# Odd weight units of a hybrid encoder block loaded from ScalarE's queue instead of SP's

## The chip, the cores and the metric

The kernel runs on one core of a Trainium2 chip. The metric is the device time of one execution in microseconds (us); of several runs the median is given. Span is the time from the first to the last profiled instruction of an execution.

## The reference, cut to what matters

One layer over 512 tokens of 2048 features, all in float32:

```python
a = rmsnorm(h, norm_mix_g)
z = a @ w_in                       # conv GLU input | q | k | v | two gates
y_conv = silu(layernorm(causal_conv31(glu(zc)))) @ w_conv_out
y_attn = banded_attention(zq, zk, zv, sinks) @ w_attn_out
h = h + (sigmoid(g_conv) * y_conv + sigmoid(g_attn) * y_attn) @ w_out
xn = rmsnorm(h, norm_ffn_g)
q = xn @ peer_w_q                  # 8 heads, two half keys each
idx, gates = product_key_top16(q, sub_keys)      # 128 expert rows per token
act = gelu(sum(u_tab[idx] * xn, -1)) * softmax(gates)
h = h + sum(act[..., None] * v_tab[idx], -2)
return rmsnorm(h, final_norm_g)
```

## The kernel before

The 512 tokens are four blocks of 128. A dense part (everything up to the choice of experts) runs twice: for group 1 (block 0) and then for group 2 (blocks 1 to 3, 384 tokens in one pass). The expert part takes the blocks one after the other: for each, 128 rows of `peer_u` and then 128 rows of `peer_v` per token.

**Weights.** Each dense part reads 106 weight units: 1 MB each, 1024 rows of 256 floats, so rows of 1 KB. Unit n lands in slot n % 4 of `raw` (NW = 4). All 212 loads are issued by the SP queue in the order of use: before unit n it waits until unit n - 4 was used (`unit_done`), then issues the load (L1309). TensorE waits for `w_loaded` of the slot ahead of each unit (in `unit`, and in `out_rows` for `w_out`). Within a dense part the units are: 0, 1 for k and v; 2 to 9 for q; 10 to 25 for the GLU, between which the attention is worked in; 26 to 49 and 50 to 73 for the two branches, in each of which two units of a gate take turns with one unit of a branch projection (`MIX_ORDER`); 74 to 89 for `w_out`; 90 to 105 for `peer_w_q`. Unit n of group 2 is 106 + n.

**Expert rows.** GpSimd issues one indirect DMA per chosen row number n: 128 tokens' rows of 8 KB, 1 MB in all, into one of seven slots of `ring` (L1281), as soon as the slot is free. VectorE consumes a slot with one instruction: L690 for a `peer_u` row, L697 and L701 for a `peer_v` row. Block 0's 256 rows are worked into VectorE's program between group 2's dense instructions, by a plan made when the program is written (`until`, `step_rows`, 2.48 us a row and 10.4 us a unit of group 2); the order is then fixed. Blocks 1 to 3 follow after the dense parts.

**ScalarE** copies or squashes most of what TensorE leaves in PSUM: L1159 (k, v), L1171 (q), L1180 (GLU gates), L1204 (branch gates, which also wait for `mix_done`, an older product of VectorE), L1229 (expert queries). TensorE's next use of a PSUM bank waits for that.

**SP** also carries, in its order among the weights: the first block of x, the small parameters, `norm_ffn_g` and the sub keys (after unit 4), the other x blocks, and for group 2 a reload of 3 MB of x (L1324), `norm_ffn_g` and the keys again.

The instructions that the change stands among are these.

Of the kernel before, what the change touches and what calls it, by code (L numbers as in the profile page):

```python
# [15 lines left out]
P = 128  # L16
# [21 lines left out]
NW = 4  # L38
# [112 lines left out]
def build(nc, x, norm_mix_g, w_in, conv_dw_w, conv_dw_b, conv_ln_g, conv_ln_b, w_conv_out, attn_sinks,  # L151
          w_attn_out, w_out, norm_ffn_g, peer_w_q, peer_sub_keys, peer_u, peer_v, final_norm_g, out):
    ctx = ExitStack()
    with ctx:
# [128 lines left out]

        def on_pe(m, n):
            return m > 0 and n % VP == VP - 1

        block = ctx.enter_context(nc.Block())

# [779 lines left out]

        @block.scalar
        def _(act):  # L1070
            def squares(m, src, junk, acc, done):
                act.activation(junk, src, ACT.Square, accum_out=acc).then_inc(done, 1)

# [82 lines left out]
            def dense(g):  # L1156
                for b in range(2):
                    act.wait_ge(*ready[("kv", g.n, b)])
                    act.activation(g.kvT[:, b, :], PS[:, b, 0:g.t], ACT.Copy).then_inc(free[b], 1)  # L1159
                for j in range(4):  # L1160
                    if j == 1:
                        for kv in range(NKV):
                            act.wait_ge(*ready[("kdup", g.n, kv)])
                            act.activation(kT[:, kv, g.t0:g.t0 + g.t], PS[:, 2 + kv, 0:g.t], ACT.Copy).then_inc(free[2 + kv], 1)
                    if j == 2:
                        act.wait_ge(*ready[("vtok", g.n)])
                        act.activation(vtok[:, g.blocks[0]:g.blocks[-1] + 1, :],
                                       PS[:, 2, 0:g.t].rearrange("p (m d) -> p m d", d=P), ACT.Copy).then_inc(free[2], 1)
                    for b in range(2):
                        act.wait_ge(*ready[("q", g.n, j, b)])  # L1170
                        act.activation(g.qT[:, 2 * j + b, :], PS[:, b, 0:g.t], ACT.Copy, scale=HD ** -0.5).then_inc(free[b], 1)  # L1171
                at(g, "q")
                for w in range(visits_of(g)):
                    u, part = divmod(w, g.visits)
                    if u < 16 and u % 4 == 1 and (part + 1) % (g.visits // 2) == 0:
                        b = (part + 1) // (g.visits // 2) - 1
                        if u // 4:
                            act.wait_ge(glu_done, CC * g.n + 2 * (u // 4 - 1) + b + 1)
                        act.wait_ge(*ready[("gate", g.n, u // 4, b)])
                        act.activation(g.glusig[:, b, :], PS[:, b, 0:g.t], ACT.Sigmoid).then_inc(free[b], 1)  # L1180
                    i, r = divmod(w, PER_V)
                    if r == QK_V + 3 and i < 4 * g.nb:
                        exps(g, i)
                    said = visit(g, w)
                    if said is not None and said[0] == "pt":
                        pt_copy(g, said[1])
                    if said is not None and said[0] == "pv":
                        if g.n and said[1] == 0:
                            act.wait_ge(xn_ready, 1)
                        o_copy(g, said[1])  # L1190
                    at(g, "glu", w)
                for branch in range(2):
                    for what, it in MIX_ORDER:
                        if what == "gate":
                            if branch and it < 2:
                                layer_norm(g, it + 1)
                            done = 32 * g.n + 16 * branch + 2 * (it - 2)
                            if it >= 2:
                                act.wait_ge(mix_done, done + 2)
                            elif branch:  # L1200
                                act.wait_ge(mix_done, 32 * g.n + 16)
                            for b in range(2):
                                act.wait_ge(*ready[("gate", g.n, branch, it, b)])
                                act.activation(g.sig[:, it % 2 * 2 + b, :], PS[:, b, 0:g.t], ACT.Sigmoid).then_inc(free[b], 1)  # L1204
                        elif branch and g.n == 0 and it == 3:
                            input_T(g2)
                        at(g, "mix", branch, what, it)
                for og in range(D // UC):
                    at(g, "out", og)
                evacuate_T(g, "xnT", g.xnT, g2T)  # L1210
                at(g, "xnT")
                for j in range(4):
                    act.wait_ge(*ready[("keys", g.n, j)])
                    act.activation(g.skT[:, 4 * j:4 * j + 4, :], PS[:, j, :].rearrange("p (i n) -> p i n", i=4),  # L1214
                                   ACT.Copy).then_inc(free[j], 1)
                for bi, m in enumerate(g.blocks):
                    for half in range(2):
                        c = g.stat(12)[0] + 2 * bi + half
                        if bi or half:
                            act.wait_ge(h_squared, 2 * m + half)  # L1220
                        squares(m, g.h[:, bi, half * (D // 2):(half + 1) * (D // 2)], g.hjunk, stat[:, c:c + 1], h_squared)
                root(g, 18, 3 + g.n)
                at(g, "stats")
                for it in range(PH):
                    for b in range(2):
                        act.wait_ge(*ready[("pq", g.n, it, b)])
                        if it >= 2:
                            act.wait_ge(*ready[("scores", g.n, it - 2, b)])
                        act.activation(g.qchunk[:, it % 2 * 2 + b, :], PS[:, b, 0:g.t], ACT.Copy).then_inc(free[b], 1)  # L1229
                    at(g, "pq", it)  # L1230

            def diagonals(m):
                act.wait_ge(hact_ready, m + 1)
# [7 lines left out]
            def final_norm(m):  # L1241
# [4 lines left out]
                act.wait_ge(fin_ms, m + 1)  # L1246
                act.activation(stat[:, c + 2:c + 3], stat[:, c + 1:c + 2], ACT.Sqrt).then_inc(fin_std, 1)

            input_T(g1)
            dense(g1)  # L1250
            dense(g2)
# [32 lines left out]
        @block.sync  # L1284
        def _(sp):
            xt = x[0].rearrange("(m p) n -> p m n", p=P)
            weights = {"w_in": w_in[0], "w_attn_out": w_attn_out[0], "w_conv_out": w_conv_out[0], "w_out": w_out[0],
                       "peer_w_q": peer_w_q[0]}
            sp.dma_start(H0[:, :], xt[:, 0, :]).then_inc(x_loaded[0], 16)
            rows = [norm_mix_g[0].rearrange("(k p) -> k p", p=P), conv_dw_b[0].rearrange("(k p) -> k p", p=P),  # L1290
                    conv_ln_g[0].rearrange("(k p) -> k p", p=P), conv_ln_b[0].rearrange("(k p) -> k p", p=P),
# [9 lines left out]
            sp.dma_start(sinks[:, :], attn_sinks[0:1, :].to_broadcast([P, NQ])).then_inc(consts_loaded, 16)  # L1301

            def unit(n):
                what, k0, c0 = unit_source(n % UNITS)
                s = n % NW
                if n >= NW:
                    sp.wait_ge(unit_done, n - NW + 1)
                view = weights[what][k0 * P:(k0 + UK) * P, :].rearrange("(k p) n -> p k n", p=P)
                sp.dma_start(raw[:, s, :, :], view[:, :, c0:c0 + UC]).then_inc(w_loaded[s], 16)  # L1309

            keys = peer_sub_keys[0].rearrange("h s n d -> n (h s) d")
            for n in range(2 * UNITS):
# [47 lines left out]
```

## Time and profile before

| | |
|---|---|
| median of 3 runs | 3669.88 us (3669.75 to 3671.27) |
| the profiled execution | 3671.65 us, span 3669.9 us |
| TensorE busy | 2170.4 us (59%) |
| VectorE busy | 2809.8 us (77%) |
| ScalarE busy | 266.3 us (7%) |
| moved by DMA | 1314.54 MB, of it 1073.81 MB expert rows (queue q0), 239.25 MB on SP's queue (q1) |
| mean granted TensorE clock | 0.785 of full speed |

The stretch up to about 460 us is group 1's dense part, from there to about 1770 us group 2's with block 0's expert rows beside it, and the rest is the expert part of blocks 1 to 3. The profiled execution is 1.8 us above the median. In the profile's rows a name such as `raw<-in_w_in` is the tile written and the tensor read; `<-` behind idle time names what ended it.

### The profile page before, as it was taken

The numbers are of one execution on the slowest core, as the hardware profiler recorded it, in microseconds if no ns is written. First come the engines' busy times: TensorE is split into PE (matmuls) and PEld (weight loads), VectorE is DVE, ScalarE is ACT, GpSimd is POOL, SyncE is SP. The second block draws the span as 40 slices with busy tenths as digits, with TensorE's granted clock in tenths as the row PEclk, the third lists the DMA queues.
The fourth block names the chain that finished last, engine by engine and source line by source line (L and its number), as shares of the span: only waits on it lengthen the run. The fifth ranks groups of instructions, "written<-read, shape, count | busy, mean of one in ns | idle before, by whom it ended". The sixth has DMA issues, their size and how long they took to land.

```text
span 3669.9 us, 23325 instructions
## 1 busy us (share of the span) xinstructions
PE 2170.4 (59%) x8363; PEld 1372.9 (37%) x8363; DVE 2809.8 (77%) x3528; ACT 266.3 (7%) x597; POOL 972.2 (26%) x1032
## 2 busy tenths in 40 slices
PE   8989988999999688899000265500026550003565
PEld 8988855655555357765000022200012220001221
DVE  2711394678987858766999988899998889998776
ACT  2120101320020000010000000000000000000000
POOL 0000031011222323200333333333333334333332
PEclk9999999999999898999555577755557775556777
DMA  8887896558889999952799999999999999999998
GB/s 284 270 297 241 277 393 257 173 206 294 301 311 407 417 360 416 398 210 69 323 428 427 427 427 428 427 411 427 427 418 427 427 427 416 427 427 428 427 427 342
DMA packets 371602, 1314.54 MB, mean 358 GB/s; under 512 B 20208, under 2 KB 237600, under 8 KB 238624
## 3 DMA queue, kind: packets, MB, share of 16 engines
q0 software_dynamic: 147456, 1073.81, 70.3%
q1 hardware_dynamic: 224032, 239.25, 19.8%
q8 instruction: 66, 1.08, 0.1%
q14 instruction: 48, 0.39, 0.0%
HBM read 1308.79 MB, written 4.19 MB: 358 GB/s over the span
## 4 chain that ended last, share of the span: by engine, by line
PE 45%; DMA 36%; DVE 14%; issue 2%; POOL 1%; ACT 1%; another core or an unknown queue 1%; DVEq 0%; POOLq 0%; SPq 0%; ACTq 0%
PE PS L326 33%; DMA ring<-in_peer_u,idx 17%; DMA ring<-in_peer_v,idx 14%; DVE ring L690 8%; PE PS L543 6%; PE PS L465 4%; DVE PS L701 3%; DMA raw<-in_w_out 2%; DMA raw<-in_w_in 1%; POOL ring L1281 1%; DMA B<-in_x 1%; PE PS L309 1%; DMA raw<-in_peer_w_q 0%; PE PS L368 0%
## 5 line engine op out<-in xcount | busy, mean ns | idle before, releaser
L543 PE MATMUL PS<-ring,O 128*128 128x512 f32 x768 | 557.7, 893 | 1359.8 <-DMA ring<-in_peer_v,idx 1359.8
L690 DVE SCALAR_TENSOR_TENSOR ring<-ring,PS 128x2048 f32<-128x2048 f32 x512 | 1160.5, 2285 | 52.1 <-DMA ring<-in_peer_u,idx 32.7
L701 DVE SCALAR_TENSOR_TENSOR PS<-ring,hact,PS 128x2048 f32<-128x2048 f32 x412 | 970.2, 2355 | 200.6 <-DMA ring<-in_peer_v,idx 144.0
L1281 POOL DMA_INDIRECT ring<-in_peer_u,idx x512 | 491.8, 960 | 1746.1 <-DVE ring L690 1210.5
L543 PEld LDWEIGHTS PS<-ring,O 128*128 128x128 f32 x768 | 213.5, 292 | 1703.3 <-DMA ring<-in_peer_v,idx 1442.2
L1281 POOL DMA_INDIRECT ring<-in_peer_v,idx x512 | 479.4, 936 | 922.0 <-DVE PS L701 427.2
L326 PE MATMUL PS<-B,raw 128*128 128x384 f32 x1856 | 621.3, 494 | 38.1 <-DMA raw<-in_w_in 37.0
L326 PEld LDWEIGHTS PS<-B,raw 128*128 128x128 f32 x1856 | 353.9, 193 | 287.5 <-DMA raw<-in_w_in 39.7
L326 PE MATMUL PS<-ring,raw 128*128 128x128 f32 x2880 | 335.3, 279 | 11.6 <-DMA raw<-in_peer_w_q 5.2
L326 PEld LDWEIGHTS PS<-ring,raw 128*128 128x128 f32 x2880 | 331.5, 196 | 14.1 <-DMA raw<-in_peer_w_q 5.3
L465 PE MATMUL PS<-raw,A 128*128 128x256 f32 x768 | 179.4, 398 | 31.7 <-DMA raw<-in_w_out 20.1
L465 PEld LDWEIGHTS PS<-raw,A 128*128 128x128 f32 x768 | 154.0, 201 | 57.3 <-DMA raw<-in_w_out 21.8
L326 PE MATMUL PS<-A,raw 128*128 128x384 f32 x512 | 166.5, 486 | 1.1 <-ACT U L1214 1.1
L855 DVE SCALAR_TENSOR_TENSOR M<-U,vecs,M 128x384 f32<-128x384 f32 x232 | 128.2, 613 | 1.5 <-DVE U L905 0.3
L326 PEld LDWEIGHTS PS<-A,raw 128*128 128x128 f32 x512 | 96.7, 190 | 67.1 <-issue 1.4
L326 PE MATMUL PS<-U,raw 128*128 128x384 f32 x256 | 88.2, 503 | 18.0 <-issue 17.5
L1239 ACT ACTIVATE O<-ident,hact 128x128 f32<-128x128 f32 x96 | 37.5, 400 | 799.0 <-PE PS L543 797.9
L938 DVE TENSOR_TENSOR ring<-PS,ring 128x128 f32<-128x128 f32 x32 | 9.0, 290 | 109.3 <-PE PS L326 109.3
L326 PE MATMUL PS<-O,raw 128*128 128x384 f32 x256 | 83.7, 486 | 0.0
L875 DVE SCALAR_TENSOR_TENSOR A<-negdist,PS 128x256 f32<-128x256 f32 x48 | 17.0, 417 | 85.3 <-PE PS L368 85.3
L326 PEld LDWEIGHTS PS<-U,raw 128*128 128x128 f32 x256 | 50.0, 197 | 55.3 <-issue 23.8
L1105 ACT ACTIVATE hact<-hid 128x128 f32<-128x128 f32 x4 | 1.2, 309 | 902.8 <-DVE gates L679 902.8
(217 smaller groups left out, 1190.3 us busy)
## 6 DMA issues: line engine op xcount, KB each, us to landing
raw<-in_w_in SPq DMA_DIRECT2D x116, 1024.0 KB, 6.3
raw<-in_w_out SPq DMA_DIRECT2D x32, 1024.0 KB, 7.9
raw<-in_peer_w_q SPq DMA_DIRECT2D x32, 1024.0 KB, 5.5
raw<-in_w_attn_out SPq DMA_DIRECT2D x16, 1024.0 KB, 6.3
raw<-in_w_conv_out SPq DMA_DIRECT2D x16, 1024.0 KB, 7.9
ring<-in_peer_u,idx POOLq DMA_INDIRECT x512, 14.5
ring<-in_peer_v,idx POOLq DMA_INDIRECT x512, 12.4
A<-in_x SPq DMA_DIRECT2D x3, 1024.0 KB, 9.7
```

What stands on the lines that cost most here:

```text
L309: ins = pe.transpose(PS[:, bank, at + j * P:at + (j + 1) * P], src, ident[:, :])
L326: ins = pe.matmul(PS[:, bank + b, 0:g.t], raw[:, s, k, b * P:(b + 1) * P], acts[k], start=start and k == 0, stop=stop and k == UK - 1)
L465: ins = pe.matmul(PS[:, m, 0:UC], g.mixT[:, u * UK + k, m * P:(m + 1) * P], raw[:, s, k, :], start=u == 0 and k == 0, stop=u == 1 and k == ...
L543: ins = pe.matmul(PS[:, b, :], diag[:, j % DG, :], ring[:, s, b * 512:(b + 1) * 512], start=j == 0, stop=j == HK // VP - 1)
L690: v.scalar_tensor_tensor(out=ring[:, s, :], in0=ring[:, s, :], scalar=1.0, in1=xy, op0=ALU.mult, op1=ALU.mult, accum_out=hid[:, n:n + 1]). ...
L701: v.scalar_tensor_tensor(out=xy, in0=ring[:, s, :], scalar=hact[:, n:n + 1], in1=xy, op0=ALU.mult, op1=ALU.add).then_inc(slot_used[s], 1)
L855: v.scalar_tensor_tensor(out=g.uT[:, c, 0:g.t] if k == TAPS - 1 else g.acc[:, j, :], in0=src, scalar=w, in1=g.acc[:, j, :], op0=ALU.mult, ...
L875: ins = v.scalar_tensor_tensor(out=g.Sc[:, b, j, lo:], in0=negdist[:, lo:], scalar=SLOPES[HG * hg + j], in1=PS[:, bank, at + lo:at + 2 * P ...
L938: v.tensor_tensor(sg if branch else to, PS[:, 2 + j, 0:g.t], sg, ALU.mult).then_inc(free[2 + j], 1)
L1105: act.activation(hact[:, :], hid[:, :], ACT.Gelu_apprx_tanh).then_inc(gelu_done, 1)
L1239: act.activation(diag[:, j % DG, :], ident[:, :], ACT.Copy, scale=hact[:, n:n + 1]).then_inc(diag_built, 1)
L1281: pool.indirect_dma_start(ring[:, s, :], None, table[0], bass.IndirectOffsetOnAxis(idx[:, m, n:n + 1], 0)).then_inc(gathered[s], 16)
```

## The change

Units with an even number are issued by SP as before. Units with an odd number are issued by ScalarE, from its own queue, at the places in ScalarE's program that `load(upto)` marks: it issues every odd unit up to `upto` that is not yet issued, and ahead of each waits for `unit_done` as SP did. SP still waits for `unit_done` ahead of every number, odd ones too, so its even loads and its other transfers keep their places. Slots, sizes, semaphores and TensorE's waits are the same.

```diff
+        def unit_view(n):
+            what, k0, c0 = unit_source(n % UNITS)
+            return weights[what][k0 * P:(k0 + UK) * P, :].rearrange("(k p) n -> p k n", p=P)[:, :, c0:c0 + UC]
...
         @block.scalar
         def _(act):
+            loaded = 1
+
+            def load(upto):
+
+                nonlocal loaded
+                while loaded <= min(upto, 2 * UNITS - 1):
+                    s = loaded % NW
+                    if loaded >= NW:
+                        act.wait_ge(unit_done, loaded - NW + 1)
+                    act.dma_start(raw[:, s, :, :], unit_view(loaded)).then_inc(w_loaded[s], 16)
+                    loaded += 2
...
+                load(g.unit0 + U_KV + 1 + NW)
                 for j in range(4):
...
                         act.activation(g.qT[:, 2 * j + b, :], PS[:, b, 0:g.t], ACT.Copy, scale=HD ** -0.5).then_inc(free[b], 1)
+                    load(g.unit0 + U_Q + 2 * j + 1 + NW)
...
                     at(g, "glu", w)
+                    if (w + 1) % g.visits == 0 and u < 16:
+                        load(g.unit0 + U_GLU + u + NW)
                 for branch in range(2):
+                    n = g.unit0 + (U_A, U_B)[branch] - 1
                     for what, it in MIX_ORDER:
+                        n += 2 if what == "gate" else 1
...
                         at(g, "mix", branch, what, it)
+                        load(n + NW)
                 for og in range(D // UC):
                     at(g, "out", og)
+                    load(g.unit0 + U_OUT + 2 * og + 1 + NW)
...
                     at(g, "pq", it)
+                    load(g.unit0 + U_PQ + 2 * it + 1 + NW)
...
+            load(NW - 1)
             input_T(g1)
...
             def unit(n):
-                what, k0, c0 = unit_source(n % UNITS)
                 s = n % NW
                 if n >= NW:
                     sp.wait_ge(unit_done, n - NW + 1)
-                view = weights[what][k0 * P:(k0 + UK) * P, :].rearrange("(k p) n -> p k n", p=P)
-                sp.dma_start(raw[:, s, :, :], view[:, :, c0:c0 + UC]).then_inc(w_loaded[s], 16)
+                if n % 2 == 0:
+                    sp.dma_start(raw[:, s, :, :], unit_view(n)).then_inc(w_loaded[s], 16)
```

On ScalarE, at the beginning of group 2 (k and v, then q), the program was this:

```order
L1159 ACTIVATE A<-PS 128x384 x2
L1171 ACTIVATE A<-PS 128x384 x2
L1164 ACTIVATE kT<-PS 128x384 x2
L1171 ACTIVATE A<-PS 128x384 x2
L1167 ACTIVATE vtok<-PS 128x384
L1171 ACTIVATE A<-PS 128x384 x4
```

and is now this (the old L1159, L1171, L1164 and L1167 are L1178, L1191, L1184 and L1187):

```order
L1178 ACTIVATE A<-PS 128x384 x2
L1087 DMA raw<-in_w_in 128x8x256
L1191 ACTIVATE A<-PS 128x384 x2
L1087 DMA raw<-in_w_in 128x8x256
L1184 ACTIVATE kT<-PS 128x384 x2
L1191 ACTIVATE A<-PS 128x384 x2
L1087 DMA raw<-in_w_in 128x8x256
L1187 ACTIVATE vtok<-PS 128x384
L1191 ACTIVATE A<-PS 128x384 x2
L1087 DMA raw<-in_w_in 128x8x256
L1191 ACTIVATE A<-PS 128x384 x2
L1087 DMA raw<-in_w_in 128x8x256
```

One load, of units 111, 113, 115, 117 and 119 in turn, now stands behind each pair of copies.

On ScalarE, in the first branch of group 1 (two copies per gate, L1204 before and L1229 now; the words in brackets are the semaphores an instruction waits for), it was this:

```order
L1204 ACTIVATE ring<-PS 128x128 [waits bank_full0]
L1204 ACTIVATE ring<-PS 128x128 [waits unit_done]
L1204 ACTIVATE ring<-PS 128x128 [waits bank_full0]
L1204 ACTIVATE ring<-PS 128x128 [waits unit_done]
L1204 ACTIVATE ring<-PS 128x128 [waits bank_full0,mix_done]
L1204 ACTIVATE ring<-PS 128x128 [waits unit_done]
```

and is now this:

```order
L1229 ACTIVATE ring<-PS 128x128 [waits bank_full0]
L1229 ACTIVATE ring<-PS 128x128 [waits unit_done]
L1087 DMA raw<-in_w_in 128x8x256 [waits unit_done]
L1229 ACTIVATE ring<-PS 128x128 [waits bank_full0]
L1229 ACTIVATE ring<-PS 128x128 [waits unit_done]
L1087 DMA raw<-in_w_attn_out 128x8x256 [waits unit_done]
L1229 ACTIVATE ring<-PS 128x128 [waits bank_full0,mix_done]
L1229 ACTIVATE ring<-PS 128x128 [waits unit_done]
L1087 DMA raw<-in_w_in 128x8x256 [waits unit_done] x2
```

The last row is units 35 and 37: unit 35, whose slot is free when unit 31 (the gate's first unit) is done, stands behind the copies that wait for unit 32.

On the SP queue, from the end of group 2's second branch, it was this (x reloaded is `B<-in_x`, the keys are `M<-in_peer_sub_keys`):

```order
L1309 DMA raw<-in_w_conv_out 128x8x256 x2
L1309 DMA raw<-in_w_out 128x8x256 x3
L1324 DMA B<-in_x 128x3x2048
L1309 DMA raw<-in_w_out 128x8x256 x2
L1327 DMA M<-in_peer_sub_keys 128x16x128
L1309 DMA raw<-in_w_out 128x8x256 x11
```

and is now this:

```order
L1335 DMA raw<-in_w_conv_out 128x8x256
L1335 DMA raw<-in_w_out 128x8x256 x2
L1350 DMA B<-in_x 128x3x2048
L1335 DMA raw<-in_w_out 128x8x256
L1353 DMA M<-in_peer_sub_keys 128x16x128
L1335 DMA raw<-in_w_out 128x8x256 x5
```

Half as many weight loads stand ahead of and between the other transfers.

## Rows read from the trace of the kernel before

**Rows 1.** The page: busy time by engine, and DMA share in 40 slices (tenths).

```profile
PE 2170.4 (59%) x8363; PEld 1372.9 (37%) x8363; DVE 2809.8 (77%) x3528; ACT 266.3 (7%) x597; POOL 972.2 (26%) x1032
...
DMA  8887896558889999952799999999999999999998
```

**Rows 2.** The chain that ended last, by time: start us, us, what.

```profile
498.92 46.44 DMA raw<-in_w_in
...
1410.06 44.76 DMA raw<-in_w_out
```

**Rows 3.** Timeline of TensorE's matmuls, 505 to 600 us: start, us, engine, line, what, count [idle before].

```profile
524.70 12.28 PE L326 MATMUL PS<-B,raw 128*128 128x384 f32 x32 [3.21 <-DMA raw<-in_w_in]
545.41 12.23 PE L326 MATMUL PS<-B,raw 128*128 128x384 f32 x32 [8.42 <-DMA raw<-in_w_in]
566.94 23.72 PE L326 MATMUL PS<-B,raw 128*128 128x384 f32 x64 [9.30 <-DMA raw<-in_w_in]
591.29 2.82 PE L326 MATMUL PS<-B,raw 128*128 128x384 f32 x8 [0.63 <-issue]
594.04 1.14 PE L368 MATMUL PS<-kT,A 64*128 64x256 f32 x8
```

**Rows 4.** TensorE's waits, 1186 to 1300 us: us in total, times, longest us.

```profile
PE PS L326 <- issue: 17.5, 2, 9.9
PE PS L326 <- DMA raw<-in_w_in: 16.0, 2, 8.1
```

**Rows 5.** TensorE's waits, 1300 to 1556 us.

```profile
PE PS L465 <- DMA raw<-in_w_out: 20.1, 4, 6.4
PE PS L465 <- DVEq L1017: 9.9, 1, 9.9
```

**Rows 6.** SP's issues at L1309, whole span: ns min/median/max, first and last start us.

```profile
L1309 SPq DMA_DIRECT2D raw<-in_w_in x116: 367/368/20624, 4.2 to 1265.1; - x116
```

**Rows 7.** The same line in the window 545 to 546 us: one issue.

```profile
L1309 SPq DMA_DIRECT2D raw<-in_w_in x1: 20624/20624/20624, 541.2 to 541.2; - x1
```

**Rows 8.** DMA by queue, 490 to 550 us: packets, MB, share of 16 engines.

```profile
q0 software_dynamic: 3026, 22.02, 87.5%
q1 hardware_dynamic: 3028, 3.05, 14.4%
```

**Rows 9.** Five stretches: us, busy us (count) by engine, PEclk, DMA share, GB/s.

```profile
480.00:570.00 90.00, 69.07 (x203) 39.22 (x202) 72.34 (x90) 4.31 (x9) 26.44 (x29) 0.90 1.02 415
570.00:600.00 30.00, 29.37 (x91) 16.67 (x90) 4.53 (x9) 3.72 (x9) 0.00 (x0) 0.96 0.42 136
600.00:1046.00 446.00, 445.53 (x1636) 265.47 (x1635) 363.11 (x600) 71.19 (x179) 68.81 (x67) 1.00 0.70 247
1046.00:1556.00 510.00, 443.63 (x1564) 306.57 (x1563) 386.54 (x265) 26.09 (x42) 139.87 (x150) 0.93 0.99 394
1343.00:1545.00 202.00, 170.29 (x729) 146.07 (x728) 150.14 (x84) 0.00 (x0) 56.19 (x60) 0.91 1.02 405
```

**Rows 10.** Timeline of the SP queue, 800 to 840 us (group 2, nothing late).

```profile
818.78 10.69 SPq L1309 DMA_DIRECT2D raw<-in_w_in  x2
```

**Rows 11.** VectorE's waits, 445 to 1775 us: us in total, times, longest us.

```profile
DVE A L875 <- PE PS L368: 85.3, 12, 38.0
...
DVE PS L701 <- DMA B<-in_x: 18.2, 1, 18.2
```

**Rows 12.** Timeline of the SP queue, 127 to 151 us (group 1, first branch).

```profile
131.54 3.94 SPq L1309 DMA_DIRECT2D raw<-in_w_in  x2
```

**Rows 13.** Timeline of ScalarE, same stretch.

```profile
138.70 0.28 ACT L1204 ACTIVATE ring<-PS 128x128 f32<-128x128 f32 x1 [1.51 <-PE PS L326]
```

**Rows 14.** SP's loads at L1309 issued between 110 and 210 us.

```profile
DMA to landing us min/median/max: 5.0/5.5/7.1
```

**Rows 15.** DMA by queue, 110 to 210 us.

```profile
q1 hardware_dynamic: 28775, 29.02, 89.9%
```

**Rows 16.** Timeline of ScalarE, 0 to 8 us.

```profile
5.68 1.91 ACT L1072 ACTIVATE ring<-H 128x2048 f32<-128x2048 f32 x1 [3.65 <-DMA H<-in_x]
```

More of the change, by code:

```diff
@@ L285, in on_pe @@
             return m > 0 and n % VP == VP - 1
+        weights = {"w_in": w_in[0], "w_attn_out": w_attn_out[0], "w_conv_out": w_conv_out[0], "w_out": w_out[0],
+                   "peer_w_q": peer_w_q[0]}
+        def unit_view(n):
+            what, k0, c0 = unit_source(n % UNITS)
+            return weights[what][k0 * P:(k0 + UK) * P, :].rearrange("(k p) n -> p k n", p=P)[:, :, c0:c0 + UC]
         block = ctx.enter_context(nc.Block())
@@ L1286, in _ @@
             xt = x[0].rearrange("(m p) n -> p m n", p=P)
-            weights = {"w_in": w_in[0], "w_attn_out": w_attn_out[0], "w_conv_out": w_conv_out[0], "w_out": w_out[0],
-                       "peer_w_q": peer_w_q[0]}
             sp.dma_start(H0[:, :], xt[:, 0, :]).then_inc(x_loaded[0], 16)
```

## Prediction, made before the result was known

> **What bounds the kernel now.** I read the page first [rows 1]. ScalarE, which takes over the issues, is busy 7% of the span, and the DMA share is at 9 in nearly all slices of the second half: the expert part of blocks 1 to 3 (from about 1770 us) runs against the DMA engines, and no weight is loaded there. So the change can act only before 1770 us. Next the chain that ended last: among its longest pieces before that time are weight loads that took some 45 us from issue to landing [rows 2]. Then TensorE's timeline and waits, to see what such a load costs. In 480 to 600 us it idles three times for a weight, 3.21, 8.42 and 9.30 us, together 20.9 us [rows 3]; in 1186 to 1300 us four times, 33.5 us (two of the four stand as "issue", each of them just ahead of a unit whose load was late) [rows 4]; in 1300 to 1556 us four times, 20.1 us [rows 5]. That is 74.5 us in three stretches. Behind each stall the units also run slower: 12.2 us for one [rows 3] against 10.32 us in an undisturbed stretch (10.69 us from the first issue's start to the second's end, less 0.37 for the second) [rows 10], at a granted clock of 0.90 instead of 1.00 [rows 9].
>
> **Why a load takes 45 us.** SP's issue takes 0.37 us at the median but up to 20.6 us [rows 6]. The issue at 541.2 us is such a one [rows 7]; at that time the loads issued at 498.9 (it landed 46.44 us later, [rows 2]) and the two after it were still on their way. So the instruction waits until a load ahead of it on the queue has drained, and in this stretch a unit drains in 20.6 us. The DMA rows say why: from 490 to 550 us the expert rows' queue moved 3026 packets and SP's 3028, one for one, though one's are 8 KB (with some 4-byte ones) and the other's 1 KB [rows 8]. A gather packet holds an engine 87.5% x 16 x 60 us / 3026 = 0.278 us, a weight packet 0.046 us; a unit has 64 rows per engine, and 64 x (0.278 + 0.046) = 20.7 us, as seen. The queue with the small packets gets its turn, and the turn is worth little. TensorE needs a unit every 10.32 us, so while gathers are queued one queue can bring only half of that.
>
> **The change, part by part.** *Two queues, so two turns.* If ScalarE's queue gets a turn of its own, a round is one gather packet and two weight packets, 0.278 + 2 x 0.046 = 0.369 us. Each queue then drains a unit in 64 x 0.369 = 23.6 us, the two together one in 11.8 us, against 20.7 now. The price is on the gathers: 9 packets per 1 MB row set and engine go from 9 x 0.324 = 2.9 us to 3.3 us.
>
> The Trainium skill speaks against this part: its page "DMA: Bandwidth & Descriptors", section "Issuing engines are not separate DMA queues", holds that DMAs started from several engines run on the same 16 DMA engines, and that starting them from several saves only the time of the issue. By that rule alone the stalls stay and the gain is 0 us; by rows 8, if the one-for-one holds per queue, it is what follows here. The same page's section "Queues, rings and completion order" has each engine going round the queues in turn, and rows 8 agree for two of them; no run shown here has a third.
>
> *First stretch (q units of group 2).* From the end of unit 109 at 498.9 us backwards and forwards by 10.32 us a unit, with kv and q copies as now: 112 is wanted at 521.5, 113 at 531.8, 114 at 542.1, 115 at 552.5, 116 at 562.8. Issues follow four units earlier, odd ones some 0.5 us later for the copies ahead of them. On ScalarE's queue 111 starts at 479, alone at 20.7 until 488.6 and then at 23.6: down at 501; 113 at 525; 115 at 548. On SP's 112 at 512, 114 at 536, 116 at 559. All come 3 to 9 us ahead of their need. So unit 116 starts at about 563.0 instead of 591.3 [rows 3]: **28.3 us**. Can VectorE follow? Now TensorE's first scores (L368) are there at 595.2 [rows 3], and VectorE has by then waited 38.0 us for them [rows 11], since 557.2. The slower gathers cost at most some 24 rows x 0.4 = 10 us there, so it is done between 557 and 567, and the scores come at about 567. Behind it the DMA share is 0.42 and then 0.70 to 1046 us, with TensorE busy 445.5 of 446 us [rows 9]: that stretch follows its TensorE and just moves forward. Bounds: 20.9 us (stalls gone, clock not regained) to 30.
>
> *Late stretches (second branch and `w_out` of group 2).* Here 53.6 us of stalls beckon, but the DMA engines are full: share 0.99 over 1046 to 1556 us, and 1.02, the highest level of any mixed stretch, over 1343 to 1545 [rows 9]. VectorE's order of rows is fixed, so the same bytes must pass before the stretch can end. Two turns bring weights sooner and gathers later; VectorE will wait for rows and TensorE for VectorE. What can be had is the idle DMA time: 510 x (1.02 - 0.99) / 1.02 = 15 us, and at the end up to 7 prefetched row sets that may come later, some 8 us net of weights that come earlier. The 3 MB reload of x, for which VectorE waits 18.2 us [rows 11] and TensorE 9.9 [rows 5], has fewer weights ahead of it on SP, but its bytes are in the same sum. Against it stand three odd loads of the second branch (units 165, 171, 177) that are issued one unit late. Bounds 0 to 23; I take half of the idle time, **8 us**, since the turns alone do not fill the gaps that the fixed order leaves.
>
> *Late issues in group 1.* Units there come every 3.57 us (3.94 less 0.37, [rows 12]), and a load lands 5.0 to 7.1 us after its issue [rows 14]; three units of lead are 10.7 us. Of the twelve odd loads a branch, three (35, 41 and 47 in the first, 59, 65 and 71 in the second: a first gate unit plus four) now wait for the gate's second unit and its copy, 0.28 us [rows 13]. They start 3.9 us late and beside the next even load: two transfers of 100 us x 0.899 x 1024 / 28775 = 3.2 us [rows 15] and about 2 us of fixed latency (5.0 less the transfer) give 8.1 to 8.4 us, where 7.1 are left. So about 1 us of stall, six times: **6 us** lost. Bounds: 0 (the 3.6 us of slack of a median load holds) to 20 (6 x 3.3, if the slowest landing of rows 14 meets the neighbour).
>
> *The start.* Units 1 and 3 are issued first of all on ScalarE; 0.8 us of issue lies under its wait for x, which ends at 5.68 after 3.65 us of idling [rows 16]. Their 1 KB rows share with x: 0.046 / 0.278 of 2.5 us, 0.4 us. In the q units of group 1, where the queue of the start is still being worked off, a shared turn can delay the unit that is wanted first by 1 to 2 us. Together **2.5 us** lost.
>
> *The 106 issues themselves*, 0.37 us each [rows 6], are 39 us of ScalarE's time and cost nothing: they stand behind its copies, and ScalarE then waits for TensorE longer than that. This cover holds only while no issue takes long: SP's long ones had loads queued ahead, and ScalarE's queue never holds more than one other unit, as odd units have two of the four slots.
>
> **Sum.** -28.3 - 8 + 6 + 2.5 = -27.8 us on the span of 3669.9, thus 3642.1, or 3643.9 in the profiled execution's own 3671.65; the median stands 1.8 us lower, so **3642 us**. A measurement here tells 0.2% (7.3 us) from no change.
>
> **Rivals.** *The queues share one turn* (the rule cited above). For it: nothing in the rows; no second such queue is seen. Then only the losses stay, 3670 + 8.5 = 3678 us, near the border of slower. Chance 0.13. *ScalarE is held by its issues.* If an issue there took as long as SP's in a full stretch, 20 us, its copies would come late and TensorE would wait for banks. It decides from 10.3 us, one unit, on: in the q units four such issues would cost about 10 us of stall each beyond what TensorE waits now. Then nothing is won and 40 us are lost: 3718 us. For it: 20.6 us in rows 7; against it, the number queued ahead. Chance 0.08. *The late stalls go too*, because gathers can give way more than I think: 53.6 + 9.9 us and some 10 us of clock more than the first stretch: 3670 - 28 - 73 + 8 = 3577 us. Against it, rows 9. Chance 0.08. *The forecast's case* has 0.62 (its own range 3625 to 3660), and 0.09 is left to mixtures: the first stretch won but two to three times the loss in group 1, 3655 to 3670.
>
> From these: faster 0.75, within 0.2% 0.13, slower 0.12. The range reaches from 3605 (first stretch and all of the late bound, without losses) to 3680 (one turn).
>
> **What would show it.** In the profile after: ScalarE's queue as a third one, with about half of the weight packets; TensorE's waits for `raw` gone between 480 and 600 us and its first scores (L368 for group 2) at about 566 us; the DMA share still about 1.0 over the late stretch, with VectorE now waiting for `ring` rows and TensorE for VectorE; ScalarE's issues at about 0.4 us. In group 1 six short waits of TensorE for `raw` in the branches. I am wrong if weights in the full stretch still drain at one unit in 20 us, if ScalarE's issues are long, or if the late stretch ends over 25 us sooner, counted from 1046 us.

## Result and the profile after

The changed kernel takes **3661.56 us** (median of 13 runs, 3658.51 to 3665.39) against 3669.88 us for the kernel before (13 runs on the same chip, 3664.52 to 3674.08). The ratio is 0.9975, with a 95% interval of 0.9968 to 0.9982: 8.3 us faster, where 28 were forecast. The profiled execution took 3659.32 us, its span is 3657.5 us; this pair of executions differs by 12.4 us, which is what the traces below have to account for: the execution before lies 1.8 us above its median and the one after 2.2 us below.

First the page, where ScalarE's queue appears (the three queue rows: packets, MB, share of 16 engines), and then the DMA queues of the first stretch, 535 to 575 us, which answer to [rows 8].

```profile
PE 2164.2 (59%) x8363; PEld 1367.5 (37%) x8363; DVE 2809.3 (77%) x3528; ACT 266.8 (7%) x597; POOL 971.8 (27%) x1032
...
q0 software_dynamic: 147456, 1073.81, 70.8%
q1 hardware_dynamic: 113792, 128.10, 10.6%
q10 hardware_dynamic: 110240, 111.16, 9.4%
```

```profile
q0 software_dynamic: 1751, 12.77, 77.4%
q1 hardware_dynamic: 1751, 1.78, 12.7%
q10 hardware_dynamic: 1752, 1.76, 12.5%
```

q10 is ScalarE's. While expert rows, SP's weights and ScalarE's weights are all queued, the three move 1751, 1751 and 1752 packets: each queue has a turn of its own. ScalarE's busy share is as before ([rows 1]). What this does in the first stretch is in TensorE's timeline, 505 to 600 us, which answers to [rows 3] (start us, us, engine, line, what, count; in brackets the idle time before it).

```profile
515.18 20.91 PE L333 MATMUL PS<-B,raw 128*128 128x384 f32 x64
...
536.25 31.13 PE L333 MATMUL PS<-B,raw 128*128 128x384 f32 x96
567.76 10.59 PE L333 MATMUL PS<-B,raw 128*128 128x384 f32 x32 [0.38 <-DMA raw<-in_w_in]
579.81 2.82 PE L333 MATMUL PS<-B,raw 128*128 128x384 f32 x8 [1.47 <-DMA raw<-in_w_in]
582.56 1.13 PE L375 MATMUL PS<-kT,A 64*128 64x256 f32 x8
```

The three stalls of 3.21, 8.42 and 9.30 us are down to 0.38 and 1.47 us. Yet unit 116 starts at 579.81 us and not at the forecast 563.0: the kernel came to this stretch late. So I cut both executions at three places that every kernel here has: TensorE's first product of group 2 with `B`; VectorE's first addition to a score of group 2 (L875 before, L882 after); TensorE's first transposition of group 2's `h` behind `w_out`. The last column is what is left of the span.

| us | group 1, to group 2's first product | to the first score | to the end of `w_out` | the rest | span |
|---|---|---|---|---|---|
| before | 457.4 | 137.9 | 959.7 | 2115.0 | 3669.9 |
| after | 472.3 | 111.5 | 956.6 | 2117.1 | 3657.5 |
| difference | +14.9 | -26.4 | -3.1 | +2.1 | -12.4 |

Group 1 loses over half of what the first stretch wins. Its loss is known less well than the first stretch's gain: in the ten profiled executions of this document in which SP alone loads group 1, the kernel before among them, the first mark lies between 451.8 and 457.7 us, 454.8 in the mean. Against that mean the loss is 17.5 us. TensorE's timeline in group 1's first branch shows where (145 to 175 us; before, the same matmuls run through without a gap), with ScalarE's copy and issue there.

```profile
144.75 12.45 PE L333 MATMUL PS<-ring,raw 128*128 128x128 f32 x110
159.67 15.52 PE L333 MATMUL PS<-ring,raw 128*128 128x128 f32 x122 [2.47 <-DMA raw<-in_w_in]
```

```profile
150.09 0.28 ACT L1229 ACTIVATE ring<-PS 128x128 f32<-128x128 f32 x1 [1.45 <-PE PS L333]
150.09 3.94 ACTq L1087 DMA_DIRECT2D raw<-in_w_in  x2
```

Unit 35's load leaves at 150.09 us, behind the copies of both gate units (two issues stand in the row: 35's and, 3.6 us on, 37's). SP's load of unit 36 leaves in the same moment. The landing times at ScalarE's line L1087 and SP's L1335, 110 to 210 us, answer to the 5.0/5.5/7.1 of [rows 14]:

```profile
DMA to landing us min/median/max: 5.3/6.7/9.7
```

```profile
DMA to landing us min/median/max: 5.2/6.1/8.6
```

All of TensorE's waits of group 1's branches, 100 to 330 us (total us, times, longest):

```profile
PE PS L333 <- DMA raw<-in_w_in: 9.6, 5, 2.5
```

And the clock behind the first of those waits, 160 to 166 us (busy us and count by engine, granted clock, DMA share, GB/s), before the change and after it:

```profile
160.00:166.00 6.00, 6.00 (x56) 6.00 (x56) 6.00 (x24) 0.28 (x1) 0.00 (x0) 1.00 0.88 282
```

```profile
160.00:166.00 6.00, 6.00 (x42) 6.00 (x41) 6.00 (x25) 0.56 (x2) 0.00 (x0) 0.72 0.67 214
```

In these 6 us TensorE does 42 matmuls instead of 56: 2.47 us of idling were followed by a granted clock of 0.72 in the mean, between the levels of 1.2 and 2.4 GHz. That is not a fixed part of the price. The fourth stall, 2.40 us, was followed by 1.00 over the next 6 us, and a wait for ScalarE of 2.10 us, which the kernel before has too (2.09), by 0.72.

In the late stretch TensorE's waits have changed their place rather than gone. 1100 to 1300 us (against [rows 4]) and 1300 to 1545 us (against [rows 5]):

```profile
PE PS L333 <- DMA raw<-in_w_in: 23.4, 4, 8.2
PE PS L333 <- issue: 2.1, 1, 2.1
```

```profile
PE PS L472 <- DVEq L1024: 21.2, 4, 12.4
PE PS L316 <- DVE B L1021: 9.3, 1, 9.3
PE PS L333 <- DVE M L945: 6.4, 1, 6.4
```

`w_out` no longer waits for weights (20.1 us in [rows 5]) but for VectorE. VectorE's waits, 445 to 1775 us, answer to [rows 11]: the 38.0 us for the first score are gone (the longest is 8.6), and waits for value rows and for the reload of x stand beside them.

```profile
DVE A L882 <- PE PS L375: 51.5, 12, 8.6
DVE PS L708 <- DMA ring<-in_peer_v,idx: 49.5, 60, 2.0
...
DVE hact L775 <- ACT hact L1124: 24.6, 1, 24.6
DVE PS L708 <- DMA B<-in_x: 20.8, 1, 20.8
```

The 23.4 us on `raw` are mostly three stalls, 8.20, 8.05 and 6.46 us, ahead of units 165, 171 and 177: the three loads that leave one unit late. In the first of them VectorE stands too, for `hact`, because the Gelu is in ScalarE's program behind the copies of that gate: 24.6 us, where its longest wait for `hact` was 13.5 before. In 1100 to 1160 us the DMA share is 0.89; the same work had 1.03 before, at 1111 to 1165 us.

```profile
1100.00:1160.00 60.00, 51.80 (x153) 29.91 (x152) 32.59 (x35) 3.56 (x6) 12.18 (x13) 0.91 0.89 347
```

### The profile page after: what moved, and what is told of

The parts are those of the page before. It is cut to its first block, busy times and chain, and to the rows that moved or that the text cites. A ratio compares the mean times of both kernels' runs of the same rounds, so it can differ in the third digit from the quotient of the medians.

```text
span 3657.5 us, 23429 instructions
## 1 busy us (share of the span) xinstructions
PE 2164.2 (59%) x8363; PEld 1367.5 (37%) x8363; DVE 2809.3 (77%) x3528; ACT 266.8 (7%) x597; POOL 971.8 (27%) x1032
## 4 chain that ended last, share of the span: by engine, by line
DMA 41%; PE 39%; DVE 16%; issue 2%; POOL 1%; ACT 1%; SPq 0%; DVEq 0%; POOLq 0%; ACTq 0%
PE PS L333 30%; DMA ring<-in_peer_u,idx 17%; DMA ring<-in_peer_v,idx 17%; DVE ring L697 7%; DVE PS L708 5%; PE PS L550 5%; DMA raw<-in_w_in 5%; PE PS L472 2%; DMA B<-in_x 1%; POOL ring L1310 1%; PE PS L316 1%; DMA raw<-in_peer_w_q 0%; PE PS L375 0%; PE PS L405 0%; PE PS L390 0%
## 5 line engine op out<-in xcount | busy, mean ns | idle before, releaser
L333 PE MATMUL PS<-ring,raw 128*128 128x128 f32 x2880 | 335.0, 279 | 23.5 <-DMA raw<-in_w_in 10.5
L333 PEld LDWEIGHTS PS<-ring,raw 128*128 128x128 f32 x2880 | 330.0, 195 | 27.1 <-DMA raw<-in_w_in 11.6
L472 PEld LDWEIGHTS PS<-raw,A 128*128 128x128 f32 x768 | 149.9, 196 | 49.0 <-issue 22.7
L945 DVE TENSOR_TENSOR ring<-PS,ring 128x128 f32<-128x128 f32 x32 | 9.1, 291 | 121.6 <-PE PS L333 121.6
L333 PEld LDWEIGHTS PS<-U,raw 128*128 128x128 f32 x256 | 49.7, 195 | 44.8 <-issue 12.4
L862 DVE SCALAR_TENSOR_TENSOR ring<-ring,vecs 128x128 f32<-128x128 f32 x240 | 64.2, 346 | 0.9
## 6 DMA issues: line engine op xcount, KB each, us to landing
raw<-in_w_out SPq DMA_DIRECT2D x16, 1024.0 KB, 10.7
raw<-in_w_out ACTq DMA_DIRECT2D x16, 1024.0 KB, 13.9
```

The costliest lines, as they stand in the source:

```text
L333: ins = pe.matmul(PS[:, bank + b, 0:g.t], raw[:, s, k, b * P:(b + 1) * P], acts[k], start=start and k == 0, stop=stop and k == UK - 1)
L472: ins = pe.matmul(PS[:, m, 0:UC], g.mixT[:, u * UK + k, m * P:(m + 1) * P], raw[:, s, k, :], start=u == 0 and k == 0, stop=u == 1 and k == ...
L862: v.scalar_tensor_tensor(out=g.uT[:, c, 0:g.t] if k == TAPS - 1 else g.acc[:, j, :], in0=src, scalar=w, in1=g.acc[:, j, :], op0=ALU.mult, ...
L945: v.tensor_tensor(sg if branch else to, PS[:, 2 + j, 0:g.t], sg, ALU.mult).then_inc(free[2 + j], 1)
```

## Experiments

The first eight kernels ran on one chip together with the kernel before (3671.68 us), the last four on another (3669.8 us). Changes are given against that. Under them lies one theory, that odd loads issued a unit late eat the gain, and two disputes: whether the late stretch is bound by the bytes of the DMA engines (theory B) or by the stalls one sees (theory A), and whether group 1's loss reaches the end.

**Issue the late loads on time**, in both groups:

```diff
                         if what == "gate":
+                            if it >= 2:
+                                load(n - 1 + NW)
```

> The six odd units of each weight group whose load stands behind both units of a gate (35, 41, 47, 59, 65, 71 and the same places of group 2) are issued as soon as the gate's first unit has freed the slot. Theory A (the late issue is what the branches of the changed kernel pay for): the stalls of TensorE before those units go. In group 1 those read so far are 2.47, 1.78, 1.57, 2.40 and 1.33 us, some 11 us with the sixth; in the late stretch 8.20, 8.05 and 6.46 us, 22.7 us. Full effect 3661.6 - 11 - 22.7 = about 3628 us. Theory B (in the late stretch the DMA engines are full, so a stall there only moves the waiting to another unit or to VectorE's ring rows): group 1 gives its 11 us, the late stretch only what the DMA engines were idle, about 0.11 of 60 us around 1100 to 1160, 7 us: about 3644 us. Theory C (group 1 loses because two loads run side by side and not because of late issues): group 1 gives nothing, 3654 to 3662 us.

Measured: **3637.8 us**, ratio 0.9905 (0.989 to 0.9921): 33.9 under the kernel before, where the changed kernel was 8.3 under it. TensorE's waits on `raw` in 100 to 330 us are gone, and the landings at L1087 in 110 to 210 us are those of [rows 14] again:

```profile
DMA to landing us min/median/max: 5.3/5.5/6.9
```

Group 2 starts at 459.2 us, 13.1 sooner than in the changed kernel. Theory C falls. The late stretch takes 945.8 us instead of 956.6: 10.8, less than half of the 22.7 us of stalls that went. Where the rest is can be read from TensorE's waits, 1100 to 1300 us, and VectorE's timeline there:

```profile
PE PS L333 <- DVE M L945: 25.0, 1, 25.0
PE PS L333 <- DMA raw<-in_w_in: 4.3, 3, 1.8
```

```profile
1265.89 2.35 DVE L708 SCALAR_TENSOR_TENSOR PS<-ring,hact,PS 128x2048 f32<-128x2048 f32 x1 [0.88 <-DMA ring<-in_peer_v,idx]
...
1295.36 2.36 DVE L708 SCALAR_TENSOR_TENSOR PS<-ring,hact,PS 128x2048 f32<-128x2048 f32 x1 [0.92 <-DMA ring<-in_peer_v,idx]
1297.63 1.01 DVE L945 TENSOR_TENSOR M<-PS,M 128x384 f32<-128x384 f32 x2
```

Between 1265.89 and 1295.36 us VectorE takes ten value rows, one every 3.28 us, 2.35 of work and 0.9 of waiting for a gather; behind them in its program stands the product (L945) that TensorE needs. Three stalls on weights became one of 25.0 us on VectorE, and `w_out` waits 15.7 us for its weights again, where the changed kernel waited 1.4. Theory A falls, and B's 7 us were too few: the idle DMA time of 1100 to 1160 us, (1.03 - 0.89) x 60 = 8.4 us, would be most of the 10.8.

**Group 2 only, group 1 only**, loads elsewhere on SP:

```diff
-            loaded = 1
+            loaded = UNITS + 1
...
-                if n % 2 == 0:
+                if n % 2 == 0 or n < UNITS:
```

> Group 1's units all come from the SP queue as in the kernel before; only group 2's odd units come from ScalarE's queue. Theory A (group 1's 15.0 us, 3.1 of them lost at the start, are the price of the odd loads in group 1, and pass one for one to the end): 3661.6 - 15 = about 3647 us. Rival (the later start of group 2 is absorbed, because something else sets the end): about 3661 us, as the changed kernel.

> The reverse: only group 1's odd units come from ScalarE's queue, all of group 2's from SP. Theory A: the kernel before plus group 1's 15 us, about 3685 us. Rival (what group 1 loses is absorbed by the long stalls on weight units after 490 us, which wait for a queue and not for the work ahead): about 3670 us.

Measured: group 2 only **3643.68 us**, 0.9923 (0.9909 to 0.9936), -28.0; group 1 only (the same conditions reversed) **3689.48 us**, 1.0049 (1.0035 to 1.0063), +17.8. Both rivals fall: group 1's loss reaches the end. The two halves add to -10.2, the whole was -8.3. The run of group 1 alone also separates the late issues from the clock. It stands level with the on-time run at the same matmul ahead of the first branch (104.43 us in both), waits five times for `raw` there, 9.1 us in all (longest 2.4), and keeps a granted clock of 1.00 behind the first of these waits (160 to 166 us). Its `w_out` starts at 330.0 us instead of 320.2, and group 2 at 469.9, 10.7 us after the on-time run.

**Group 2 only, and on time** (both edits above):

> Group 1 all on SP, group 2's odd units on ScalarE's queue and its six late loads issued on time. Theory A (late issues cost their stalls in full): 3647 - 22.7 = about 3624 us. Theory B (the late stretch is bound by the DMA engines' full share): 3647 - 7 = about 3640 us, and TensorE's waits move to VectorE, which waits for ring rows.

Measured: **3632.8 us**, 0.9896 (0.988 to 0.9911), 10.9 under group 2 with late loads. About midway between the theories. TensorE again waits once, 26.8 us, for L945. This kernel is 5.0 us under the one with both groups on two queues and on time, and their runs do not overlap (3631.3 to 3634.4 against 3635.2 to 3638.1): even on time the second queue costs something in group 1.

**The first stretch only**, odd units 107 to 131:

```diff
-            loaded = 1
+            loaded = UNITS + 1
...
-                while loaded <= min(upto, 2 * UNITS - 1):
+                while loaded <= min(upto, UNITS + U_A - 1):
...
-                if n % 2 == 0:
+                if n % 2 == 0 or n < UNITS or n >= UNITS + U_A:
```

> Only the odd units from 107 to 131, those of group 2's k, v, q and GLU work, come from ScalarE's queue; group 1 and everything from unit 132 on is as in the kernel before. Theory A (the first stretch is worth its 26.5 us, and the second queue in the late stretch with three late issues brings 2 to 3 us): about 26.5 us under the kernel before, 2 us above the run with all of group 2. Rival (the late stretch did bring the 8 us of the forecast, and the first stretch less): some 8 us above the run with all of group 2, about 20 us under the kernel before.

Measured: **3649.16 us**, 0.9942 (0.9928 to 0.9956): -22.5, 5.5 over group 2 only. The two intervals overlap, and this kernel's runs spread from 3643 to 3653, so the times don't separate 2 from 8 us for the late stretch. The trace does better: its first stretch takes 111.6 us like the others', its late stretch 960.7, against 957.5 for group 2 only: 3.2 us.

**Units 1 and 3 on SP**, the rest as in the first run:

```diff
-            loaded = 1
+            loaded = NW + 1
...
-                if n % 2 == 0:
+                if n % 2 == 0 or n < NW:
```

> All odd units on ScalarE's queue and the late ones issued on time, as in the first of these runs, but units 1 and 3 stay at the head of SP's queue. Theory A (3 us lost at the start pass through): 3637.8 - 3 = about 3635 us. Rival (the start is absorbed by a wait on ScalarE 100 us later, which ended at nearly the same time in both kernels): about 3638 us. With 13 of the 15 us of group 1 given back by the on-time issues, 2 to 3 us are left for the start.

Measured: **3633.94 us**, 0.9895 (0.988 to 0.9911), 3.9 under the first run; the intervals overlap and settle nothing. TensorE's first row in the changed kernel and in this one:

```profile
13.12 0.33 PE L355 MATMUL PS<-ident,ring 56*128 56x56 f32 x1 [13.12 <-DMA sinks<-in_attn_sinks]
```

```profile
7.57 0.33 PE L355 MATMUL PS<-ident,ring 56*128 56x56 f32 x1 [7.57 <-DMA sinks<-in_attn_sinks]
```

ScalarE's early units do delay the small constants by over 5 us, and group 1's first product by 3.1 (18.61 against 15.51 before; 15.53 here). At group 2's start 0.9 us of it is left (459.2 against 458.3), well within the 5.9 us by which that mark scatters where SP alone loads group 1.

**Fewer bytes in the late stretch:**

```diff
+                    k = UK // 2 if U_B <= loaded - UNITS < U_OUT else UK
-                    act.dma_start(raw[:, s, :, :], unit_view(loaded))
+                    act.dma_start(raw[:, s, 0:k, :], unit_view(loaded)[:, 0:k, :])
```

> The kernel with group 2 alone on two queues and on-time issues, but the 12 odd units 157 to 179 of group 2's second branch load only 4 of their 8 row groups (the other half of the product is computed from what stood in the buffer, so the result differs). It takes 12 x 0.5 MB = 6.3 MB off a stretch in which the engines move some 405 GB/s: 15.5 us. Theory B (the late stretch is bound by what the DMA engines carry): about 15 us under that kernel's 3632.8, 3617 us, and VectorE's waits for ring rows shrink there. Theory A (bound by TensorE and by the arrival of single units, the DMA share being full by the way): within 4 us of 3632.8, since no unit of that branch was late any more.

Measured: **3625.21 us**, 0.9875 (0.9859 to 0.9891), 7.6 under the kernel it is built on; by the cuts the late stretch went from 945.9 to 937.7, 8.2 us. That is half of B's price and twice A's bound: neither holds alone. TensorE still waits 24.5 us for L945, and 16.9 for `w_out`'s weights instead of 20.4. Which share of the stretch the bytes bind was not settled.

**Take value rows out of the late stretch**, then place rows in the rounds of `w_q`. With value rows of block 0 counted at 3.28 us, VectorE's laid-out program has fewer of them ahead of each dense step (three rows a round are shown; one run has two):

```diff
-                        yield 2.48
+                        yield 3.28 if m == 0 else 2.48
...
                         chosen = it + 1
                         dense_op(t, 8.9)
+                        for _ in range(3):
+                            step_rows()
```

> The kernel with group 2 alone on two queues and on-time issues, and one number more: where VectorE's program is laid out, a value row of block 0 counts 3.28 us (the cadence that the trace shows for it there) and not 2.48, so that some 25 of its rows move from the late stretch behind or into the w_q stretch, where the DMA engines are at 0.3 to 0.65 and VectorE idles 7.1 us in each round. Theory B (the gathers' bytes in the late stretch hold up everything): TensorE's waits there, 53 us, go for the larger part, and the rows are made up in idle time: 20 to 45 us under 3632.8. Rival (the moved rows lengthen the w_q stretch by as much, since VectorE's program carries them in front of the rankings): within 5 us of 3632.8.

> The run with rows counted at 3.28 us ended its dense part 56 us sooner and gave it all back: in the w_q stretch only 9 rows were taken, the DMA share fell to 0.36 and VectorE idled 7.1 us in each round, and the rest of block 0's rows came behind. Here two rows are placed in each of the 8 rounds, behind the choice. Theory (the total follows the time in which the DMA engines idle before 1750 us): 16 rows of 2.4 us move under TensorE's q products: 3638 - 38 = about 3600 us. Rival (rows ahead of a ranking hold up the banks that TensorE needs, and each round grows by what it is given): about 3638 us.

> As the run with two rows a round, with three: 7.2 us of rows against 7.13 us of idle time in a round. Theory: 24 rows of 2.4 us, 3638 - 58 = about 3580 us. Rival (there is no room for the third row, since a gather's landing comes on top): as with two, or some us above it.

> The kernel before, all weights on SP's queue, with the same two changes of VectorE's order (rows at 3.28 us, three in each round). Theory B (in the late stretch the second queue was worth little only because the DMA engines were full; with fewer rows there a queue that drains a unit in 20 us is the bound): the second queue is worth more than the 39 us that it brought with the old order, so this run stands over 40 us above the same order with two queues, about 3625 us or more. Rival (fewer rows in flight relieve the one queue as well): it stands only the 28 us of the first stretch above it, about 3608 us.

> Group 2 on two queues, on-time issues, the old count of 2.48 us a row, and three rows in each round of the w_q stretch: block 0's last rows and then score rows of block 1, whose indices the rounds choose. Theory (idle DMA time before 1750 us sets the total): the stalls of the late stretch stay, but up to 24 rows of 2.4 us move into the idle time: 3632.8 - 58 = about 3575 us. Rival (block 1's rows can't begin there, or hold up the rankings): about 3633 us.

Measured, all against the kernel before, with the cuts:

| kernel | median us | ratio (95%) | first stretch | late stretch | rest |
|---|---|---|---|---|---|
| on time, group 2 | 3632.8 | 0.9896 (0.988 to 0.9911) | 112.0 | 945.9 | 2118.2 |
| rows at 3.28 | 3637.96 | 0.9911 (0.9897 to 0.9925) | 112.0 | 885.0 | 2187.4 |
| and 2 rows a round | 3610.96 | 0.9838 (0.9825 to 0.9852) | 111.7 | 883.3 | 2156.5 |
| and 3 rows a round | 3598.85 | 0.9805 (0.9791 to 0.9818) | 111.5 | 883.5 | 2142.9 |
| the same, SP alone | 3622.3 | 0.9866 (0.9851 to 0.9881) | 137.6 | 887.2 | 2142.5 |
| 3 rows a round, old count | **3590.88** | 0.9783 (0.977 to 0.9796) | 111.6 | 945.7 | 2075.9 |

Counting rows at 3.28 us took 61 us off the late stretch and gave 69 back behind it: my theory had the moved rows falling into idle time, the time, 5.2 us over the on-time kernel, is nearly the rival's, but its reason is not. The w_q stretch, 1448 to 1632 us, did not grow; it got hardly any rows (10 transfers at POOL), and the DMA engines idled there. The stretch in the kernel with 3.28, and in the last kernel, whose rounds take rows (1514 to 1700 us):

```profile
1448.00:1632.00 184.00, 182.34 (x665) 114.06 (x664) 121.05 (x494) 22.46 (x42) 9.37 (x10) 1.00 0.40 142
```

```profile
1514.00:1700.00 186.00, 184.19 (x666) 116.05 (x666) 157.80 (x514) 22.86 (x43) 26.33 (x26) 0.99 0.66 248
```

TensorE's 182 to 184 us and the stretch itself are nearly the same in both; VectorE took 37 us more of work in it at no cost. Against the on-time kernel (0.42 in this stretch) the share rises by 0.24, and 0.24 x 186 = 45 us; the rest of its span is 42.3 us shorter. So in these kernels the end follows the DMA time that is idle ahead of 1750 us. VectorE's idle time in the stretch went with it, as its waits there show, on-time kernel and last kernel:

```profile
DVE M L621 <- PE PS L492: 44.5, 7, 7.2
```

```profile
DVE M L621 <- PE PS L492: 1.7, 1, 1.7
```

That VectorE sets the end instead is ruled out by the part behind: from 1800 to 3500 us the DMA share is 1.01 at 425 GB/s in the kernel before, the on-time one and the last one alike, while VectorE is busy 88 to 89%.

The rows placed in the rounds gave 25.1 us (two), 37.2 (three) and 40.0 (three, old count), each kernel taken against the kernel before on its own chip, where 38, 58 and 58 were expected: the rival of no gain falls, the price of a row was too high. The run with SP alone puts the second queue at 23.5 us in the new order. By the cuts it is worth 26.1 in the first stretch and, with fewer rows there, only 3.7 in the late one. Theory B's "over 40" falls. The best kernel of all, 78.9 us under the one before, keeps the old count: two queues in group 2, loads on time, three rows a round.

## Why the prediction was wrong, step by step

**The direction and the mechanism of the first stretch held, the size did not**: 8.3 us of 27.8, 12.4 in the profiled pair. Of the 15.4 us that this pair is short, 1.9 are the first stretch's, 6.4 group 1's (14.9 lost instead of 8.5) and 7.0 the late stretch's with what lies behind it.

- *Two queues, two turns*: held. 1751, 1751, 1752 packets; the rival of one shared turn falls. By the rule in the Trainium skill's "DMA: Bandwidth & Descriptors", section "Issuing engines are not separate DMA queues", the gain would have been 0 us; here the measurement decides otherwise where gathers are queued: 26.4 us in the first stretch. The three counts agree with the Trainium skill's same page, section "Queues, rings and completion order", which has the engines go round the queues.
- *First stretch, 28.3 us*: 26.4 measured; in the eleven kernels with two queues there it is 25.9 to 26.9, in the two others 0.1 and 0.3. The absolute time forecast for unit 116, 563.0, missed by 16.8 us, 14.9 of them brought along from group 1.
- *ScalarE held by its issues*: fell as expected; each of its 106 issues takes 0.37 to 0.60 us, and the longest of SP's weight issues is down from 20.6 to 3.6 us.
- *Late issues in group 1, 6 us*: **the step that failed.** Measured 13.1 from the changed kernel to the on-time one, and 10.7 from the run of group 1 alone to the on-time one, in one execution of each; by the medians that run puts late issues and start together at 17.8, for a forecast of 8.5. The mechanism was right, three odd loads a branch behind a gate's second unit; the price per load is 1.8 to 2.2 us instead of 1. I priced one load beside one neighbour, 8.1 to 8.4 us to landing. The trace has up to 9.7, for the late load and for the odd one after it, which follows 3.6 us behind on the same queue: units 35, 36, 37 and 38 took 9.5, 8.6, 9.7 and 8.2 us. Six stalls were forecast; there are five, 9.6 us together. The other 3.5 us of the 13.1 are mostly the clock's: in 130 to 215 us TensorE's matmuls took 2.4 us more than at their usual pace (79.17 us for 690, against 85.00 for 764 on time). The run of group 1 alone had no such fall behind the same stalls, so the 2.4 us belong to that execution and are no fixed part of each load's price.
- *The start, 2.5 us*: 3.1 at the first product. What is left of it at the end is not settled: 0.9 to 1.8 at group 2's start in single executions, 5.0 us for all of group 1 on two queues on time by the medians, of which 3.9 went with units 1 and 3. What I had not seen was the wait for the constants behind ScalarE's units; I had priced x.
- *Late stretch, 8 us*: 3.1 measured, and 2.1 given back behind it, 1.0 in all; this term failed as well. That stretch is full, as forecast, and VectorE waits for rows and TensorE for VectorE, as forecast. But "three odd loads one unit late" stood there without a price of their own. They cost 10.8 us (11.6 between the two runs of group 2 alone): during their stalls the DMA engines ran at 0.89, and in the first of them VectorE idled for `hact`. On time, the late stretch gives 13.9 us and 4.7 come back behind it, 9.2 in all, near the 8.
- *The ranges*: two bounds do not follow from what the prediction says of them. The first stretch and the late one at their bounds, 30 and 23 us, give 3617 and not 3605. Two to three times the loss in group 1 gives some 3648 to 3654 from the 6 us, or 3650 to 3659 from the 8.5, and not 3655 to 3670; the time came to lie there because the late term failed too.

**The sum by the trace**: -26.4 - 3.1 + 14.9 + 2.1 = -12.5 us by the rounded terms, -12.4 by the spans. Both wrong terms have one root: a load placed one instruction group too late. Without its term for late issues the forecast is -28.3 - 8 + 2.5 = -33.8 us, and with the loads on time 33.9 were measured. So close a match is partly luck: 2.0 us less in the first stretch stand against 1.2 more in the late one, and group 1's mark alone scatters by 5.9.

## What to carry to other kernels

When a DMA's issue moves into another engine's program, look for each instance at what stands ahead of it in that program, and price the instance with its neighbours on the queues: with a prefetch of four buffers, an issue one unit late put two transfers side by side and delayed the two behind them (9.5, 8.6, 9.7 and 8.2 us to landing, against 5.5 at the median). In the stretch whose DMA share is at 1.0, over half of the 22.7 us of stalls that were removed came back elsewhere, and 10.8 were won; what paid was to seek a stretch behind it in which the DMA engines idle, and to move work into that. A cut of every run at three marks that all kernels share told more than any list of waits.

## What was not expected

- The rule that the prediction cites as a rival did not decide here: beside the gathers' queue a second weight queue had a turn of its own. A 1 MB unit drained in 20.6 us on one queue; with two TensorE did three units running in 31.1 us.
- The granted clock did not follow the length of a stall: over the next 6 us it was 0.72 behind one of 2.47 us and behind a wait of 2.10, but 1.00 behind one of 2.40, and 1.00 behind 2.37 us in the run of group 1 alone.
- Six reordered issues among 212 were worth 11 to 13 us in group 1, nearly half of what the whole change won elsewhere.
